# Gated linear attention branch: PSUM banks redistributed, four sets of sums of squares, every fourth unit normed on ScalarE

### What does this kernel compute?

```python
attn = jnp.einsum('nbhid,nbhjd->nbhij', q_in, k_in) * causal      # scores
o_intra = jnp.einsum('nbhij,nbhjv->nbhiv', attn, vc)
def step(state, inp):
    q_i, k_i, v_i, dec = inp
    o = jnp.einsum('bhid,bhdv->bhiv', q_i, state)
    state = dec[:, :, 0, :, None] * state + jnp.einsum('bhjd,bhjv->bhdv', k_i, v_i)
    return state, o
...
o = o_intra + o_inter
...
o_gla = rmsnorm(o_gla, g_gla[l]).astype(x.dtype).reshape(B, S, GLA_DV)   # per head of 256
y_gla = (o_gla * jax.nn.silu(z_gla)) @ w_proj_gla[l]
```

### What does the change do?

The eight banks of PSUM are given out anew in the GLA stage: the scores go from two banks (0 and 2) to one (0), the values from two (3 and 4) to three (2, 3 and 4); z (7 and 1) and the increments (5 and 6) stay. The small tile of sums of squares and inverse roots has four sets in place of two. The norm of units 3, 7, ..., 31 is done by ScalarE, as two activations of 128x256 (copy with a scale per partition) from the same bank, in place of one VectorE operation of 128x512; it stands in ScalarE's order where st2a stands, after the squares of the following unit and before the next z group's silu.

```diff
--- before.py
+++ after.py
@@ -339,7 +339,7 @@
     posf = A.tile(F32, NT)
     freqrow = A.tile(F32, 16)
     st0 = A.tile(F32, 3 * NT)
-    ss4 = [A.tile(F32, 6) for _ in range(2)]
+    ss4 = [A.tile(F32, 6) for _ in range(4)]
     iota_i = junk.bitcast(I32)[:, 0:128]
 
 
@@ -468,9 +468,9 @@
             B.take(st, (7, 1)[n_z % 2])
             n_z += 1
         elif st[0] == "st0":
-            B.take(("A", st[1]), (0, 2)[st[1] % 2])
+            B.take(("A", st[1]), 0)
         elif st[0] == "st1":
-            B.take(("o", st[1]), 3 + st[1] % 2)
+            B.take(("o", st[1]), 2 + st[1] % 3)
             if st[1] // 2 < NT - 1:
                 B.take(("ps", st[1]), 5 + st[1] % 2)
     for n, st in enumerate(MERGE):
@@ -715,7 +715,7 @@
         load_slot("zm")
         load_slot("wpm")
         for u in range(2 * NT):
-            ss = ss4[u % 2]
+            ss = ss4[u % 4]
             if u == 28:
                 load_slot("gm0")
             e.wait_ge(a_oss, 2 * u + 2)
@@ -1170,12 +1170,23 @@
                         filled(("o", u - 2))
                     engine.activation(out=Sbf[p][(t + 1) % 2].rearrange("p l v -> p (l v)"), in_=Sst[p].rearrange("p l v -> p (l v)"), func=AF.Copy).then_inc(a_sbf, 1)
                 b = filled(("o", u))
-                if u >= 2:
-                    evacuated(("o", u - 2))
+                if u >= 4:
+                    evacuated(("o", u - 4))
                 for l in range(2):
                     if u >= 1:
                         e.wait_ge(a_oss, 2 * (u - 1) + l + 1)
-                    engine.activation(out=junk2[l], in_=bank(b)[:, l * 256:(l + 1) * 256], func=AF.Square, accum_out=ss4[u % 2][:, l:l + 1]).then_inc(a_oss, 1)
+                    engine.activation(out=junk2[l], in_=bank(b)[:, l * 256:(l + 1) * 256], func=AF.Square, accum_out=ss4[u % 4][:, l:l + 1]).then_inc(a_oss, 1)
+            elif st[0] == "st2a" and st[1] % 4 == 3:
+
+                u = st[1]
+                t = u // 2
+                b = B.of["o", u][0]
+                e.wait_ge(g_ors, u + 1)
+                if t >= 2:
+                    e.wait_ge(d_ogn[t % 2], 16 * (t // 2))
+                for l in range(2):
+                    op = engine.activation(out=ogn[t % 2][:, 512 + 256 * l:768 + 256 * l], in_=bank(b)[:, l * 256:(l + 1) * 256], func=AF.Copy, scale=ss4[u % 4][:, 4 + l:5 + l])
+                op.then_inc(B.drained[b], 1)
 
 
         e.wait_ge(v_zog, 2 * NT)
@@ -1436,14 +1447,14 @@
                         else:
                             op = STT(out=Sst[p][:, l, :], in0=Sst[p][:, l, :], scalar=dec[:, 2 * p + l, t:t + 1], in1=s_ap, op0=ALU.mult, op1=ALU.add)
                     op.then_inc(B.drained[b], 1)
-            elif st[0] == "st2a":
+            elif st[0] == "st2a" and st[1] % 4 < 3:
                 u = st[1]
                 b = B.of["o", u][0]
                 t, p = divmod(u, 2)
                 e.wait_ge(g_ors, u + 1)
                 if t >= 2:
                     e.wait_ge(d_ogn[t % 2], 16 * (t // 2))
-                TT(out=r3(ogn[t % 2][:, 512 * p:512 * (p + 1)], 2), in0=r3(bank(b), 2), in1=ss4[u % 2][:, 4:6].unsqueeze(2).to_broadcast([128, 2, 256]), op=ALU.mult).then_inc(B.drained[b], 1)
+                TT(out=r3(ogn[t % 2][:, 512 * p:512 * (p + 1)], 2), in0=r3(bank(b), 2), in1=ss4[u % 4][:, 4:6].unsqueeze(2).to_broadcast([128, 2, 256]), op=ALU.mult).then_inc(B.drained[b], 1)
             elif st[0] == "st2b":
                 u = st[1]
                 t, p = divmod(u, 2)
```

### What does the profiler show before the change?

The page is one execution under the profiler, slowest core; times in us unless marked ns, Lnnn a source line. Parts: engine busy times, 40 slices in busy tenths (PEclk is TensorE's granted clock), DMA queues, the critical chain, the costliest instruction groups (busy, mean ns, idle before and its releaser), DMA issues.

```text
span 770.3 us, 12019 instructions; the slowest of 8 cores (764.3 to 770.3 us)
## 1 busy us (share of the span) xinstructions
PE 718.6 (93%) x3704; PEld 344.2 (45%) x3704; DVE 391.1 (51%) x632; ACT 435.6 (57%) x768; POOL 60.0 (8%) x153
## 2 busy tenths in 40 slices
PE   4789989989989999999989999899999999999996
PEld 2544444444444444433334555444444444444442
DVE  5666644655355222366646888633222243333676
ACT  6587578888898788666655666532222111111544
POOL 4212010000000000000002333310000000000000
PEclk9999999999999999999999999999999999999999
DMA  7886081000000000600072343589320200000696
GB/s 159 229 194 117 10 127 21 1 15 1 1 15 1 1 1 1 109 1 0 1 117 42 76 70 77 96 155 193 78 55 0 55 1 1 1 0 1 210 305 250
DMA packets 37759, 53.71 MB, mean 70 GB/s; under 512 B 27569, under 2 KB 28081, under 8 KB 35650
## 3 DMA queue, kind: packets, MB, share of 16 engines
q1 hardware_dynamic: 34386, 33.48, 16.5%
q0 software_dynamic: 3312, 19.47, 15.0%
HBM read 56.28 MB, written 8.39 MB: 84 GB/s over the span
## 4 chain that ended last, share of the span: by engine, by line
PE 70%; DVE 9%; issue 7%; DMA 6%; ACT 6%; POOL 1%; DVEq 0%; SPq 0%; ACTq 0%; POOLq 0%
PE psum L989 14%; PE psum L915 7%; PE psum L999 7%; PE psum L984 7%; PE psum L885 6%; PE psum L903 5%; PE psum L818 5%; PE psum L931 4%; DMA arena<-x 4%; PE psum L978 4%; DMA arena<-arena 2%; DVE arena L1437 2%; PE psum L922 2%; PE psum L781 2%; ACT arena L1101 2%
## 5 line engine op out<-in xcount | busy, mean ns | idle before, releaser
L1101 ACT ACTIVATE arena<-psum 128x1024 bf16<-128x1024 f32 (+1 forms) x160 | 146.1, 934 | 30.5 <-PE psum L885 16.3
L1184 ACT ACTIVATE arena<-psum 128x512 f32<-128x512 f32 x64 | 38.2, 597 | 155.3 <-PE psum L989 155.3
L989 PE MATMUL psum<-arena 128*128 128x512 bf16 x512 | 120.9, 379 | 0.0
L885 PE MATMUL psum<-arena 96*128 96x512 bf16 (+1 forms) x320 | 89.1, 347 | 2.8 <-ACT arena L1101 2.0
L931 PE MATMUL psum<-arena 128*128 128x512 bf16 x384 | 90.2, 384 | 1.3 <-ACT arena L1157 1.3
L903 PE MATMUL psum<-arena 128*128 128x512 bf16 (+1 forms) x320 | 84.7, 346 | 5.5 <-DVE arena L1372 5.5
L989 PEld LDWEIGHTS psum<-arena 128*128 128x128 bf16 x512 | 50.0, 98 | 60.7 <-issue 0.5
L818 PE MATMUL psum<-arena 128*128 128x512 bf16 x256 | 74.0, 378 | 0.4 <-ACT arena L1020 0.2
L984 PE MATMUL psum<-arena 128*128 128x512 bf16 x256 | 60.5, 379 | 0.0
L915 PE MATMUL psum<-arena 128*128 128x512 bf16 x256 | 58.2, 380 | 0.4 <-DVE arena L1309 0.4
L1477 DVE SCALAR_TENSOR_TENSOR arena<-arena,psum 128x512 bf16<-128x512 f32 x32 | 22.0, 687 | 70.8 <-ACT arena L1184 70.8
(11 more groups left out here) (148 smaller groups left out, 999.1 us busy)
## 6 DMA issues: line engine op xcount, KB each, us to landing
arena<-x SPq DMA_DIRECT2D x32, 512.0 KB, 6.5
arena<-w_blocks POOLq DMA_DIRECT2D x16, 1024.0 KB, 11.1
out<-arena SPq DMA_DIRECT2D x15, 512.0 KB, 4.4
arena<-w_cq POOLq DMA_DIRECT2D x3, 256.0 KB, 11.2
arena<-arena SPq DMA_DIRECT2D x12, 64.0 KB, 2.3
arena<-w_uq POOLq DMA_DIRECT2D x1, 576.0 KB, 8.0
arena<-w_ckv POOLq DMA_DIRECT2D x1, 512.0 KB, 18.0
arena<-w_ukv POOLq DMA_DIRECT2D x1, 512.0 KB, 12.3
```

Source lines behind the costliest of these rows:

```text
L885: mm = engine.matmul(bank(b + m)[:, n0:512], lhsT=Kall[0:96, i, kt * 128:(kt + 1) * 128], rhs=Qall[0:96, i, c * 512 + n0:(c + 1) * 512], s ...
L989: mm = engine.matmul(bank(b), lhsT=wg[:, kc, cols], rhs=hT[:, kc, sl], start=(kc == 0), stop=(kc == 7))
L1101: engine.activation(out=PT[u % NPT][:, :, n0:512], in_=bank2(b)[:, :, n0:512], func=AF.Exp, scale=SCALE).then_inc(B.drained[b], 1)
L1184: engine.activation(out=yt[n % 2], in_=bank(b), func=AF.Tanh, scale=0.5).then_inc(B.drained[b], 1)
```

### How fast was the old version?

| what | value |
|---|---|
| profiled execution: its time / the span of its slowest core | 771.94 us / 770.3 us |
| spans of the cores | 764.3 to 770.3 us |
| busy PE / PEld / DVE / ACT / POOL, whole span | 93% / 45% / 51% / 57% / 8% |
| window 420 to 440 us (20.00 us): busy PE / DVE / ACT / POOL | 19.03 / 17.77 / 13.49 / 6.16 us |
| window 480 to 490 us (10.00 us): busy PE / DVE / ACT / POOL | 8.13 / 6.75 / 5.47 / 3.14 us |
| DVE: mask L1422 / state update L1437 (two per unit) / norm L1446 | mean 417 / 477 / 687 ns |
| DVE: kst L1416 / gate product L1455 | mean 683 / 414 ns |
| ACT: silu L1157 / state copy L1171 / square L1178 (two per unit) and its read of the sum | mean 595 / 630 / 369 and 197 ns |
| POOL: L722 / L724 | mean 191 / 690 ns |

### What was expected?

It took TensorE to bound the kernel, waiting in each unit for VectorE's norm to free a value bank. Winning 5.4 to 7.8 us in 27 units, with the last iterations about even, summed to 6 us off: 766.3 us, range 763.5 to 770.5.

### Did it help?

The kernel now needs 0.95% less time.

The changed kernel takes 765.0 us (median of 4 runs, 763.65 to 765.82) against 772.11 us before (771.88 to 772.59): a ratio of 0.9905, 95% interval 0.989 to 0.9921, 7.1 us less. The profiled execution of the changed kernel took 764.86 us, with spans of 758.6 to 763.3 us on its cores.

A forecast was written before the change was run, and what follows sets the result against it.

The forecast's parts named there:

- TensorE's floor: GLA stage: the 5,888 columns of a unit pass TensorE in about 2.48 us, against 2.79 us taken per unit.
- The 8.8 us of idle weight loads: GLA stage, TensorE: idle time of weight loads ahead of the value matmuls, set beside the 8.4 us of waiting.
- its 8.4 us: GLA stage, TensorE: 0.31 us per unit above its own pace, in about 27 units; the full gain, not all expected.
- the wait at the value matmuls: TensorE waits for VectorE's norm to free a value bank; with three banks that norm lies one iteration back, so it goes.
- one score bank costs nothing: GLA stage scores: the mask is done over 1 us before the next scores are due, so no cost.
- a ring of about 5.5 us for two units: State copy through squares, GpSimd, norm, gate product, kst, mask to state update: already taut, keeps the gain under 8.4 us.
- Its term for that ring in the changed kernel: Means along that path: 10.0 to 10.3 us for four units, not 11.16; 5.4 to 7.8 us won in 27 units.
- the next limit: VectorE, 17.77 of 20 us busy; giving away one norm in four saves 0.17 us per unit, to near 2.35.
- the few iterations whose z group needs a product: Four or so: the 0.93 us wait mostly stays; perhaps 0.5 us won once, taken back by unit 27's norm on ScalarE.
- The other side that it named: ScalarE's norm delays silu, state copy, z banks by 1 us or more in eight units; about 774 us; chance of slower 0.05.
- what is won in the stage reaches the end: After the GLA stage TensorE is never idle, so the time won there comes off the whole kernel.
- The sum: Whole kernel: 6 us off, for a forecast of 766.3 us.

### Why was the prediction right, and where it missed?

The measured outcome: the changed kernel takes 765.0 us in place of 772.11. The main cause is that two limits of nearly the same length were lifted together in the GLA stage, and TensorE went from 2.81 us per unit with waits to its own 2.49 without any: 24 units took 59.9 to 60.3 us in place of 67.5. One limit was the wait for one of two value banks. The other was the ring of state copy, squares, GpSimd's root, norm, gate product, kst, mask and state update of the odd units. With the new banks alone, all norms on VectorE, the 24 units took 64.0 us and the time fell by 0.4%; the pace was then the ring's, 5.48 us for two units. With ScalarE's norm alone and the old banks they took 75.7 us and the time rose by 1.2%. With the new banks and as many norms on ScalarE, but those of even units (2, 6, ..., 30) instead of odd ones, they took 64.0 us again. So the banks gave about 3.5 us, and the norm of an odd unit, on top of them, 3.9 us.

Point by point:

- The forecast put TensorE's floor at 2.48 us per unit, from 0.216 us per 512 columns. It measured 2.49. The 8.8 us of idle weight loads that it set beside its 8.4 us is no second witness: weight loads overlap the matmuls, and in the same stretch (376 to 486 us) the value matmuls themselves waited 4.1 us for the norm, in 12 places. Nothing in the rows makes the agreement of the two sums more than chance.
- It said that the third value bank would take away the wait at the value matmuls. It did: between 414 and 472 us the slowest core's trace has no wait of TensorE at all.
- It said that one score bank costs nothing, as the mask is done over 1 us before the next scores. In the 24 units it costs nothing, though the margin falls to 0.83 us in places (mask done at 442.48 us, scores at 443.31). In the last units TensorE waits there for the mask, 0.81, 0.81 and 1.54 us. The mask in turn waits for the silu and its product, and TensorE waits for it again at the last unit's values (1.20 us), so the rows speak for the ring and not the bank; no run with a second score bank decides it.
- It said that a ring of about 5.5 us for two units would keep part of the gain, and that giving ScalarE the norm in every second pair cuts it. Both were shown: 5.48 us with the banks alone, and no gain in the 24 units from a norm taken out of an even unit.
- Its term for that ring in the changed kernel was sized too long: 10.0 to 10.3 us for four units, so 0.2 to 0.29 us won per unit (10.3 gives 0.215, so the lower end of its 5.4 to 7.8 us for 27 units should have been 5.8). TensorE kept 9.97 us for four (2.49 each), and the 24 units won 7.4 us, all of the 0.31 us per unit that the forecast had called the full gain, where the term gives 4.8 to 7.0. The ring no longer set the pace; VectorE's state update waited 0.20 us for TensorE. The forecast also left out that a third bank lets TensorE run ahead: with the banks alone the pace was 2.49 us up to unit 10.
- It named VectorE's load as "the next limit". It was none: with the new banks, a quarter of its norms gone won nothing in the 24 units when they were those of even units, and with the new banks and all norms VectorE stood idle for 0.66 us of every 5.48. Its own estimate for the changed kernel, 2.35 us of VectorE per unit, comes to 2.31 from its figures (17.77 of 20 us at 2.79 us per unit, less 0.17), and 2.23 was measured (31.35 of 35 us).
- It said that the few iterations whose z group needs a product would come out even, half a us won and taken back. The ring that it named there, of silu, product, mask, update, copy and squares, does set the pace (3.58 us per unit, before and after). The sizes failed: from unit 28 to 31 these iterations gave back 1.63 us, of which 0.24 came back behind them. ScalarE's norm of unit 27 costs 0.73 us; with the late norms back on VectorE the three gaps fell from 11.47 to 10.74 us. The other 0.90 us is one gap that had been 2.68 us and became 3.58. The likely reason, not isolated by a run, is that TensorE now reaches the slower ring early and only waits longer there; no run shows the half us that was to be won once.
- The other side that it named, ScalarE's norm holding up TensorE, is real with two value banks (12.1 us of waits in seven places) and costs nothing in the 24 units with three.
- It said that what is won in the stage reaches the end. It does: from the merge's first matmul on, the slowest cores took 255.5 us before and 255.4 after.
- The sum was 6 us, and 7.1 were measured. From unit 4 on the traces show 6.0 us, so there the sum is met, but by luck: its two errors, the 24 units sized too modestly and the last ones too kindly, cancelled. The rest lies ahead of unit 4, mostly in the first four units (12.2 us before and 11.1 us after, as means over the cores), whose length scatters between 9.8 and 14.5 us over the cores of all kernels traced; no run ties it to the change.

### What carries over to other kernels?

When several engines pass a unit around, write down every ring with its start-to-start length and compare it with the pace of the bounding engine. If two rings are near it, lifting one alone wins little: here the banks alone gave 0.4% and the moved operation alone cost 1.2%, and both together gave 1%.

Which instance of an operation is moved matters more than how much work is moved: an odd unit's norm gave 3.9 us, an even unit's nothing. And a stage that runs faster arrives earlier at the next slower ring, so count the given-back time there before summing; an operation moved for the fast iterations should not be moved in the slow ones without looking at the wait there.

### What did the runs show of the hardware?

A VectorE operation can hold up a small GpSimd operation beside it. kst, the keys scaled for the state, is a VectorE product of two operands in SBUF, and the root is GpSimd's inverse root of 128x2 elements. With the new banks, all norms on VectorE and kst put behind the state update, kst took 0.68 us throughout. The root took 0.69 us when it had started 0.31 us before kst, and 1.23 to 1.25 us when both started within 0.02 us of each other. With the new banks and kst in its old place, the small scaling ahead of the root was hit instead: 0.72 us in place of its usual 0.19, with kst beside it. The gate product, also of two SBUF operands, added 0.25 us to a root (0.94 in place of 0.69) that started 0.02 us behind it. The state update, of one operand in SBUF and one in PSUM, added nothing: in the kernel before, a root that started 0.05 us behind it took 0.69 us.

The Trainium skill, SBUF — State Buffer, section "Who interferes with whom", says that a VectorE instruction with two SBUF inputs contends with a GpSimd instruction that reads SBUF, and that the order of issue decides which of them is blocked. This case's trace agrees with the contention: 0.53 to 0.56 us were added to GpSimd's operation beside a VectorE operation of 0.68 us. On the order it agrees only in part: kst, when it started second by 0.31 us, wasn't lengthened, and in the lengthened pairs the starts lie too close together to say which was first.

Such a collision depends on phase. With kst moved, one gap of 0.45 us on GpSimd between its two small operations tipped the pattern, on seven of eight cores, from no collision to one in every pair of units, and it stayed there; on the eighth core it tipped 11 us before that gap. The trace doesn't show the cause of the gap. One such gap, of 0.44 to 0.46 us, stands in the slowest core's trace of every kernel here, between 439 and 448 us, and in the others no long root followed it.
